# Three empty beats in the output projection of two tiles, and late gates multiplied two beats behind

## Chip, core and metric

One NeuronCore of a Trainium2 chip runs the whole program. The metric is the device time in microseconds (us) of one execution. It is shown as the median of three runs.

## What is computed

One decoder layer for a prompt of 512 rows and a sample group of 32 rows, with the same weights. Cut to what matters here:

```python
h = x * (1 + sc1) + sh1
z = h @ w_in                      # qa, fa, ia, ga, qb, kb, vb, qi, ki, wi, gate_a, gate_b
oa = hgrn2_recurrence(...)        # branch A
ob = sparse_attention(...)        # branch B: indexer, top-k keys, attention with T5 bias
merged = sigmoid(gate_a) * oa + sigmoid(gate_b) * ob
x = layer_norm(ALPHA * x + g1 * (merged @ w_out))
h2 = x * (1 + sc2) + sh2
x = layer_norm(ALPHA * x + g2 * peer_ffn(h2))
# peer_ffn: per row 8 heads x 16 experts out of 16384:
#   q = h2 @ w_q; scores against 2 x 128 sub keys; top 16 of each half; top 16 of the 256 pairs
#   out = sum_e g_e * gelu(u_tab[e] . h2) * v_tab[e]
```

## The kernel before

The program has blocks one after another; the last, from about 840 us to the end, is the shared block, and the change lies in it alone. The prompt is four tiles of 128 rows, in the code t = 0 to 3 (the third and fourth are t = 2 and t = 3), and the sample group is t = 4 (TILES).

In the shared block two kinds of work run side by side. One is the experts: 544 gathers ("jobs"), each of 128 rows of `peer_uv` with u and v side by side, 1 MB, issued by GpSimd (L1214) into a ring of nine buffers `uv` (RING). DVE takes the dot product of each job (L1640), ScalarE computes gelu and the gates and spreads them into `dg` (L1469 to L1481, a ring of eight), and PE adds the v halves up (`values`, L1257), which frees the buffer. Two jobs make a group, so there are 272 groups.

The other is the trunk for the next tiles, cut into small steps and laid out by hand on **beats**. Beat q of DVE and ScalarE is group q and then the steps in `beats[q]`; in beat q PE does `values(q - 1)` and then the same steps; GpSimd does its steps and then issues the gathers of group q + 4. Every engine goes through the beats in order, and only semaphores tie them together. `put(first, per, *steps)` lays steps on beats from `first` on, `per` to a beat.

For a tile t the steps are: `idx` (indexer), `top` (DVE, 32 rounds of two instructions on the scores) and `sel`; `att` (attention, seven parts); `y` (output projection `project`, L1327, eight pieces of 128 columns); `norm` (four parts); `flip`; `query` (18 steps: PE projects 128 columns, L1346, two steps on DVE searches the 16 best of 128 scores, L1710 to L1714, and with each second search does the pairs of a head, L1719 to L1728); `pick` (nine parts, DVE); `spread` (ScalarE's DMAs that bring experts and gates into the gathers' order). The stage of the sample group starts at beat S = 162 with `sset`, then `six` from 170 (indexer against cached keys, L1366 and L1370).

Weights for `y`, `query` and `late` come in chunks of 512 KB through a ring `wr` of six slots, loaded by SP in the order of use (`pieces_w`, L1077). Slots 3 to 5, the vectors, x1 and h2 lie over the buffers of the attention. So SP, before piece 3 of `y`, waits for the merge of the attention, loads five vectors (`vectors`, L1099 to L1105) and x (L1107), and only then the chunks of pieces 3, 4 and on. Before piece 0 of a tile it waits for `u_top` (the last search of the tile before), and issues `tile_loads` (bias 2 MB, q, gates; L1063 and L1058). In place of a piece 0 for the sample group it leaves the loop, and issues 64 key pages of 32 KB (L1153) and then `qipad` (L1166), for which `six` waits.

`late` (32 steps, two to a pair e, the last in beat 17): gates and q for the tiles behind the first are projected from `htb` (L1304), evicted by ScalarE into `stage` (L1528, L1530) and stored to HBM by SP (L1087 to L1094). For the pairs 9, 11, 13 and 15 DVE multiplies the sigmoid half with the silu half beside it (L1814) before it is stored; SP's `tile_loads` for t = 1 wait for the last store. The multiplication stands in the beat of the pair's second step.

Beats before, for t = 2 (t = 3): y 72 to 79 (126 to 133), norm 80 to 83 (134 to 137), flip 85 (139), query 86 to 103 (140 to 157), pick 104 to 112 (158 to 166), spread 113 and 114 (167 and 168). Around them: idx of t = 3 at 106 and 107, top 108 to 115, sel 116, att 117 to 125.

Of the kernel before, what the change touches and what calls it, by code (L numbers as in the profile page):

```python
# [48 lines left out]
PH, PK, TOPK = 8, 128, 16  # L49
# [3 lines left out]
LATE = 32  # L53
# [58 lines left out]
def program(nc, a, o):  # L112
# [12 lines left out]
    def sem(name):  # L125
        if name in stores:
            return stores[name]
        live.append(nc.alloc_semaphore(name))
        return live[-1]
# [18 lines left out]
    def bank(i, w=512, p=P, off=0):  # L148
        return PS[0:p, 512 * i + off:512 * i + off + w]
# [777 lines left out]
    z_ga, t_ga, b_ht, b_ev, b_mul = (sem(f"{k}") for k in ("z_ga", "t_ga", "b_ht", "b_ev", "b_mul"))  # L927
    b_sp = [sem(f"b_sp{i}") for i in range(3)]
    PAIRS = LATE // 2
    is_raw = lambda e: e >= PAIRS // 2 and e % 2 == 1  # L930
# [23 lines left out]
    def put(first, per, *steps):  # L954

        for i, s in enumerate(steps):
            beats[first + int(i / per)].append(s)

    def att(t):
        return [("att", t, p) for p in range(7)]  # L960

    def norms(t):
        return [("norm", t, k) for k in range(4)]

    def picks(t):
        return [("pick", t, k) for k in range(9)]

    def tile_steps(t):
        idx = [("idx", t, h) for h in range(IH)] if t else []
        tops = [("top", t, r) for r in range(KSEL_P // 8)] if t else []  # L970
        return idx, tops + [("sel", t, 0)], [("y", t, c) for c in range(KD)], [("query", t, n) for n in range(2 * PH + 2)]

    i0, s0_, y0, q0 = tile_steps(0)
    lates = [("late", 0, d) for d in range(LATE)]
# [10 lines left out]
            tail0.append(lates.pop(0))  # L985
    put(-1, 1e9, *s0_, *att(0), *y0, *norms(0), ("flip", 0, 0), ("h2r", 0, 0), ("h2r", 1, 0), *mixed_in, *tail0, ("spread", 0, 0), ("spread", 0, 1))
    put(0, 1, *lates)
    for t, b in ((1, 0), (2, 52), (3, 106)):
        ix, tp, ys, qs = tile_steps(t)
        put(b, 2, *ix)  # L990
        b1 = b + 2
        put(b1, 2 if t == 1 else 2, *tp)
        b2 = len(lates) + 3 if t == 1 else b1 + 9
        put(b2, 1 if t == 1 else 0.75, *att(t))
        b3 = b2 + (7 if t == 1 else 9)
        put(b3, 1.5 if t == 1 else 1, *ys)
        b4 = b3 + (6 if t == 1 else 8)
        put(b4, 1, *norms(t))
        b5 = b4 + (4 if t == 1 else 5)
        put(b5, 1, ("flip", t, 0))  # L1000
        put(b5 + 1, 1.5 if t == 1 else 1, *qs)
        b6 = b5 + (13 if t == 1 else 19)
        put(b6, 2 if t == 1 else 1, *picks(t))
        b7 = b6 + (5 if t == 1 else 9)
        put(b7, 1, ("spread", t, 0), ("spread", t, 1))
        put(max(b5 + 2, GT * t - HT + 1), 1, ("h2r", 2 * t, 0))
        put(32 * (2 * t) + 2, 1, ("h2r", 2 * t + 1, 0))
# [16 lines left out]
    for t in range(TILES):  # L1024
# [2 lines left out]
    put(NG, 1e9, ("fload", TILES, 0), *[("fin", TILES, k) for k in range(5)])  # L1027

    pieces_w = [(kind, t, k) for q in range(-1, NG + 1) for kind, t, k in beats[q]
                if kind in ("y", "late") or kind == "query" and k < 2 * PH]  # L1030
    use_at, slot_at, nth_at, before = {}, {}, {}, {}
    held, uses, nxt = [None] * WRING, [0] * WRING, 0
    for n, piece in enumerate(pieces_w):
# [14 lines left out]
    with nc.Block() as block:  # L1048
# [196 lines left out]
        def _(pe):  # L1245
# [51 lines left out]
            def late(d):  # L1297
                if d == 0:
                    pe.wait_ge(b_ht, 16)
                if d >= 2:  # L1300
                    pe.wait_ge(b_ev, 2 * (d - 1))
                w = chunk_in(("late", 0, d))
                for k in range(KD):
                    last = nc.tensor.matmul(bank(4 + d % 2, BW), w[:, k, :], htb[:, k, :], start=k == 0, stop=k == KD - 1)  # L1304
                last.then_inc(w_use, 1)

            def attend(t, p):
                if p < 4:
                    logits(H * t + 2 * p)
                    logits(H * t + 2 * p + 1)  # L1310
                if 1 <= p <= 4:
                    flip(H * t + 2 * p - 2)
                    flip(H * t + 2 * p - 1)
                if 2 <= p <= 5:
                    weighted(H * t + 2 * p - 4)
                    weighted(H * t + 2 * p - 3)

            def project(t, c):
                r = rowsof(t)
                if c == 0 and t < TILES:  # L1320
                    pe.wait_ge(t_merge, 2 * (t + 1))
                elif c == 0:
                    pe.wait_ge(s_merge, 2)
                w = chunk_in(("y", t, c))
                for k in range(KD):
                    lhs = mgt[:, k, :] if t < TILES else mgS[:, k, :]
                    last = nc.tensor.matmul(SPAN(0, P * c, P * c + P, r), lhs, w[:, k, :], start=k == 0, stop=k == KD - 1)  # L1327
                last.then_inc(w_use, 1)

            def flip_rows(t):  # L1330
                r = rowsof(t)
                pe.wait_ge(u_h2, t + 1)
                for k in range(KD):
                    last = nc.tensor.transpose(SPAN(4, P * k, P * k + r), h2[0:r, P * k:P * k + P], ident[0:r, 0:r])
                last.then_inc(u_tr, 1)
# [66 lines left out]
            def step(kind, t, k):  # L1402
                if kind == "idx":
                    n = IH * (t - 1) + k
                    if k == 0:
                        pe.wait_ge(t_add, H * t)
                        if t >= 2:
                            pe.wait_ge(u_top, 16 * t)
                    if n >= 2:
                        pe.wait_ge(t_rel, n - 1)  # L1410
                    nc.tensor.matmul(bank(n % 2, widths[t]), qi_s[:, k, P * t:P * t + P], ki_s[:, 0:widths[t]], start=True, stop=True).then_inc(t_ix, 1)
                elif kind == "att":
                    attend(t, k)
                elif kind == "late":
                    late(k)
                elif kind == "y":
                    project(t, k)
                elif kind == "flip":
                    flip_rows(t)
                elif kind == "query":  # L1420
                    query(t, k)
                elif kind == "six":
                    index_keys(t)
                elif kind == "smid" and t == 1:
                    pe.wait_ge(s_relw, 1)
                    for lo, hi in pieces:
                        last = nc.tensor.matmul(SPAN(3, lo, hi, ST), fold2[:, :], rels[:, lo:hi], start=True, stop=True)
                    last.then_inc(s_fold, 1)
                elif kind == "sk":
                    sample_keys(t)  # L1430
                elif kind == "smask":
                    pe.wait_ge(s_sels, 1)
                    for g in range(2):
                        for lo, hi in pieces:
                            last = nc.tensor.matmul(cols(g, lo, hi), expand[:, :], sels[:, lo:hi], start=False, stop=g == 1 or lo < PAST)
                        last.then_inc(s_sl, 1)
                elif kind == "sflip":
                    for g in range(2):
                        pe.wait_ge(s_norm, g + 1)
                        past, new = (0, PAST) if g == 0 else (ST, 0)  # L1440
                        for s in range(PAGES):
                            nc.tensor.transpose(SPAN(3 * g, P * s, P * s + P), ps_s[:, g, past + P * s:past + P * s + P], ident[:, :])
                        nc.tensor.transpose(bank(2 + 3 * g, P, ST), ps_s[:, g, new:new + ST], ident[:, :]).then_inc(s_tr, 1)
                elif kind == "sv":
                    sample_values(t)
# [6 lines left out]
            for q in range(-1, NG + 1):  # L1452
                if q >= 1:
                    values(q - 1)
                for s in beats[q]:
                    step(*s)

        @block.scalar
        def _(act):
# [70 lines left out]
                nc.scalar.activation(stage[:, e % 3, at:at + ST], bank(4 + d % 2, ST, P, 3 * P), fn, scale=sc).then_inc(b_ev, 1)  # L1530

            def step(kind, t, k):
                if kind == "late":
                    late(k)
                    return
                if kind == "idx":
                    n = IH * (t - 1) + k
                    act.wait_ge(t_ix, n + 1)
# [89 lines left out]
        def _(dve):  # L1628
# [172 lines left out]
            def step(kind, t, k):  # L1801
# [6 lines left out]
                    c.step(nc.vector.tensor_copy(selp[:, 0:P], causal[:, :]))  # L1808
                elif kind == "sel":
                    c.step(nc.vector.tensor_scalar(selp[:, 0:widths[t]], lg[:, 0, 0:widths[t]], MARK, NEG, ALU.not_equal, ALU.mult))  # L1810
                elif kind == "late" and k % 2 == 1 and is_raw(k // 2):
                    e = k // 2
                    dve.wait_ge(b_ev, 2 * (k + 1))
                    c.step(nc.vector.tensor_tensor(stage[:, (e - 1) % 3, :], stage[:, (e - 1) % 3, :], stage[:, e % 3, :], ALU.mult), b_mul)  # L1814
                elif kind == "att":
                    if k == 0:
# [108 lines left out]
```

## Time and profile before

| | |
|---|---|
| median of 3 runs | 2665.59 us (2662.75 to 2685.82) |
| profiled execution | 2674.75 us, span 2673.0 us |
| granted TensorE clock, mean | 0.817 |
| busy share PE, DVE, ACT, POOL | 72%, 54%, 22%, 27% |
| DMA moved | 811 MB, 303 GB/s over the span |

A row of a timeline is: start, duration, engine, line, operation, tiles written and read, count, and in brackets how long the engine was idle before it and who released it. PEclk is the granted clock of TensorE, 1.0 being 2.4 GHz. SPq is SP as an issuer of DMAs.

### The profile page before, as it was taken

The numbers are of one execution on the slowest core, as the hardware profiler recorded it, in microseconds if no ns is written. First come the engines' busy times: TensorE is split into PE (matmuls) and PEld (weight loads), VectorE is DVE, ScalarE is ACT, GpSimd is POOL, SyncE is SP. The second block draws the span as 40 slices with busy tenths as digits, with TensorE's granted clock in tenths as the row PEclk, the third lists the DMA queues.
The fourth block names the chain that finished last, engine by engine and source line by source line (L and its number), as shares of the span: only waits on it lengthen the run. The fifth ranks groups of instructions, "written<-read, shape, count | busy, mean of one in ns | idle before, by whom it ended". The sixth has DMA issues, their size and how long they took to land.

```text
span 2673.0 us, 26168 instructions
## 1 busy us (share of the span) xinstructions
PE 1914.2 (72%) x8208; PEld 1033.1 (39%) x8208; DVE 1446.2 (54%) x2953; ACT 578.3 (22%) x1902; POOL 718.8 (27%) x625
## 2 busy tenths in 40 slices
PE   5999995885597985575576766667645668849655
PEld 2877542554563433341142421324311223525311
DVE  1001016563372636489855899657954996343654
ACT  1010001111012543212322223322221113111221
POOL 0000002220102332423235333343433333333342
PEclk8999997675798997787788876879868787675779
DMA  9347311223657989999999999999999999999797
GB/s 316 128 164 272 111 29 34 57 67 133 214 166 255 380 318 350 419 391 352 368 374 420 408 401 396 356 393 419 404 366 346 399 383 410 384 373 387 278 408 308
DMA packets 213306, 811.06 MB, mean 303 GB/s; under 512 B 29705, under 2 KB 94057, under 8 KB 140210
## 3 DMA queue, kind: packets, MB, share of 16 engines
q0 software_dynamic: 81280, 589.48, 55.3%
q1 hardware_dynamic: 119954, 198.71, 21.6%
q10 hardware_dynamic: 11936, 21.22, 2.6%
q8 instruction: 67, 1.10, 0.2%
q14 instruction: 69, 0.57, 0.1%
HBM read 785.02 MB, written 26.66 MB: 304 GB/s over the span
## 4 chain that ended last, share of the span: by engine, by line
DMA 23%; PE 21%; DVE 17%; issue 8%; SPq 4%; POOL 2%; ACT 1%; ACTq 1%; DVEq 0%; POOLq 0%
DMA uv<-in_peer_uv,eidr 12%; PE PS L1257 7%; PE PS L1304 7%; DMA wr<-in_w_oq 5%; PE PS L1346 3%; DVE uv L1640 3%; DVE m L1670 2%; SPq L1153 2%; DVE sels L1671 2%; PE PS L1327 2%; DMA uv<-in_peer_uv,eid 1%; DMA vec<-mod_d 1%; DMA qbt<-mix_d 1%; SPq L1147 1%; PE PS L1398 1%
## 5 line engine op out<-in xcount | busy, mean ns | idle before, releaser
L1257 PE MATMUL PS<-uv,dg 128*32 128x512 f32 x2176 | 748.6, 770 | 447.5 <-ACT dg L1481 420.7
L1640 DVE CUSTOM_DVE_ANT_0 uv<-uv,h2r 128x1024 f32<-128x1024 f32 x544 | 674.4, 1240 | 448.5 <-DMA uv<-in_peer_uv,eidr 379.5
L1214 POOL DMA_INDIRECT uv<-in_peer_uv,eidr x512 | 572.3, 1118 | 1239.4 <-PE PS L1257 1006.6
L1257 PEld LDWEIGHTS PS<-uv,dg 128*32 128x32 f32 x2176 | 198.5, 128 | 862.3 <-ACT dg L1481 568.9
L1469 ACT ACTIVATE acts<-dots 128x2 f32<-128x2 f32 x272 | 55.3, 203 | 1112.8 <-DVE dots L1640 1088.5
L1346 PEld LDWEIGHTS PS<-h2T,wr 128*128 128x128 f32 x1280 | 170.8, 215 | 64.1 <-issue 60.4
L1304 PE MATMUL PS<-htb,wr 128*128 128x416 f32 x512 | 184.5, 516 | 0.0
L1346 PE MATMUL PS<-h2T,wr 128*128 128x128 f32 (+1 forms) x1280 | 182.1, 300 | 1.1 <-ACT h2T L1556 1.1
L416 PE MATMUL PS<-hT,wb 128*128 128x272 f32 (+1 forms) x672 | 159.2, 399 | 13.1 <-PEq L134 13.1
L416 PEld LDWEIGHTS PS<-hT,wb 128*128 128x128 f32 (+1 forms) x672 | 120.5, 180 | 54.8 <-issue 20.0
L1481 ACT ACTIVATE dg<-fold,wts 128x32 f32<-128x32 f32 x544 | 140.8, 305 | 0.0
L1304 PEld LDWEIGHTS PS<-htb,wr 128*128 128x128 f32 x512 | 95.3, 190 | 88.9 <-issue 88.9
L1475 ACT ACTIVATE wts<-acts,gater 128x1 f32<-128x1 f32 x512 | 122.8, 286 | 8.4
L411 PE MATMUL PS<-wb,hT 128*128 128x512 f32 (+3 forms) x320 | 113.0, 512 | 0.0
L1327 PE MATMUL PS<-wr,mgt 128*128 128x128 f32 x512 | 75.5, 312 | 45.7 <-DMA wr<-in_w_oq 44.2
L1327 PEld LDWEIGHTS PS<-wr,mgt 128*128 128x128 f32 x512 | 70.6, 223 | 68.1 <-DMA wr<-in_w_oq 50.8
L471 DVE TENSOR_TENSOR ga<-ga,sg 128x512 f32<-128x512 f32 x2 | 1.4, 691 | 170.0 <-ACT sg L449 170.0
L375 POOL DMA_DIRECT2D w_ada_p<-in_w_ada x16 | 8.5, 529 | 301.9 <-PE PS L384 242.2
L736 PE MATMUL PS<-vc,kd_t 128*128 128x512 f32 x64 | 53.5, 982 | 35.2 <-ACT kd_t L615 34.5
L411 PEld LDWEIGHTS PS<-wb,hT 128*128 128x128 f32 (+1 forms) x320 | 49.5, 174 | 64.0 <-issue 63.8
L684 DVE SCALAR_TENSOR_TENSOR st<-st,eb,PS 128x128 f32<-128x128 f32 x120 | 41.7, 348 | 54.9 <-PE PS L736 51.0
L573 POOL TENSOR_TENSOR vc<-v_s,ownchunk 128x512 f32<-128x512 f32 x32 | 33.1, 1039 | 111.3 <-PE PS L736 108.2
(271 smaller groups left out, 2002.5 us busy)
## 6 DMA issues: line engine op xcount, KB each, us to landing
wr<-in_w_oq SPq DMA_DIRECT2D x120, 512.0 KB, 10.6
wb<-in_w_in SPq DMA_DIRECT2D x15, 2048.0 KB, 10.2
w_ada_p<-in_w_ada POOLq DMA_DIRECT2D x16, 1024.0 KB, 8.0
wr<-in_w_late SPq DMA_DIRECT2D x32, 512.0 KB, 4.1
w_ada_b<-in_w_ada SPq DMA_DIRECT2D x8, 1024.0 KB, 20.9
h2r<-h_d ACTq DMA_DIRECT2D x32, 256.0 KB, 10.7
uv<-in_peer_uv,eidr POOLq DMA_INDIRECT x512, 14.2
vec<-mod_d SPq DMA_DIRECT2D x12, 512.0 KB
```

Of the source, the lines that this page charges most:

```text
L411: last = nc.tensor.matmul(bank(b0, ID + IH if kind == "kw" else 512, m), hT[:, k, lo:lo + m], rhs, **fl)
L416: last = nc.tensor.matmul(bank(b0 + half, N // 2, m), w[:, lo:lo + m], hT[:, k, N // 2 * half:N // 2 * (half + 1)], **fl)
L736: nc.tensor.matmul(bank(2 + t % 2), kd_t[:, h % 2, t, :], vc[:, t, :, :], start=True, stop=True).then_inc(r_ds, 1)
L1214: nc.gpsimd.indirect_dma_start(out=uv[j % RING][:, :], out_offset=None, in_=table, in_offset=bass.IndirectOffsetOnAxis(ids, 0)).then_inc(e ...
L1257: mm = nc.tensor.matmul(PS[ST * g:ST * g + ST, at:at + 512], dg[:, j % DR, :], uv[j % RING][:, D + 512 * half:D + 512 * half + 512], start ...
L1304: last = nc.tensor.matmul(bank(4 + d % 2, BW), w[:, k, :], htb[:, k, :], start=k == 0, stop=k == KD - 1)
L1327: last = nc.tensor.matmul(SPAN(0, P * c, P * c + P, r), lhs, w[:, k, :], start=k == 0, stop=k == KD - 1)
L1346: last = nc.tensor.matmul(bank(n % 2, r), w[:, k, :], h2T[:, k, 0:r], start=k == 0, stop=k == KD - 1)
L1469: nc.scalar.activation(acts[:, q % 2, :], dots[:, q % 2, :], ACT.Gelu).then_inc(e_act, 1)
L1475: nc.scalar.activation(wts[:, q % 2, j % GROUP:j % GROUP + 1], acts[:, q % 2, j % GROUP:j % GROUP + 1], ACT.Copy, scale=w).then_inc(e_wts, 1)
L1481: nc.scalar.activation(dg[:, j % DR, :], fold2[:, :], ACT.Copy, scale=wts[:, q % 2, j % GROUP:j % GROUP + 1]).then_inc(e_dg, 1)
L1640: c.step(nc.vector.tensor_tensor_reduce(out=uv[j % RING][:, 0:D], in0=uv[j % RING][:, 0:D], in1=h2r[:, q // HT % 2, g % 2, :], scale=1.0, ...
```

## The change

The pieces 0 to 2 of `y` stay where they are at t = 2 and t = 3; pieces 3 to 7 come three beats later, and the norm and all that is laid out from it (flip, query, pick, spread) also three beats later. For the last two `idx`, `top`, `att` and the sample stage keep their beats, since their beats are counted from a fixed one. DVE's product of the late gates is done two beats behind the eviction; for the last a step `("late", 0, 33)` is added in beat 19, in which PE, ScalarE and SP do nothing.

```diff
     put(0, 1, *lates)
+    put(len(lates) + 1, 1, ("late", 0, LATE + 1))
     for t, b in ((1, 0), (2, 52), (3, 106)):
...
-        put(b3, 1.5 if t == 1 else 1, *ys)
-        b4 = b3 + (6 if t == 1 else 8)
+        if t == 1:
+            put(b3, 1.5, *ys)
+        else:
+            put(b3, 1, *ys[:3])
+            put(b3 + 6, 1, *ys[3:])
+        b4 = b3 + (6 if t == 1 else 11)
         put(b4, 1, *norms(t))
...
     pieces_w = [(kind, t, k) for q in range(-1, NG + 1) for kind, t, k in beats[q]
-                if kind in ("y", "late") or kind == "query" and k < 2 * PH]
+                if kind == "y" or kind == "late" and k < LATE or kind == "query" and k < 2 * PH]
...
-                elif kind == "late":
+                elif kind == "late" and k < LATE:
                     late(k)
...
-                if kind == "late":
+                if kind == "late" and k < LATE:
                     late(k)
-                    return
...
-                elif kind == "late" and k % 2 == 1 and is_raw(k // 2):
-                    e = k // 2
-                    dve.wait_ge(b_ev, 2 * (k + 1))
+                elif kind == "late" and k % 2 == 1 and is_raw(k // 2 - 1):
+                    e = k // 2 - 1
+                    dve.wait_ge(b_ev, 2 * (k - 1))
                     c.step(nc.vector.tensor_tensor(stage[:, (e - 1) % 3, :], stage[:, (e - 1) % 3, :], stage[:, e % 3, :], ALU.mult), b_mul)
```

## Rows read from the trace of the kernel before

**Rows 1.** The page, span in 40 slices: busy tenths of PE and DMA.

```profile
PE   5999995885597985575576766667645668849655
DMA  9347311223657989999999999999999999999797
```

**Rows 2.** Windows at the projection of t = 2: busy, PEclk, DMA share, GB/s.

```profile
1380.00:1390.00 10.00, 0.00 (x0) 0.00 (x0) 2.61 (x6) 1.11 (x5) 1.91 (x2) 0.62 1.02 417
1390.00:1400.00 10.00, 9.62 (x46) 6.28 (x48) 3.26 (x5) 1.11 (x5) 1.89 (x2) 0.70 1.02 415
```

**Rows 3.** Waits of PE, 1340:1420 and 1700:1780 us: total, times, longest.

```profile
PE PS L1327 <- DMA wr<-in_w_oq: 10.9, 1, 10.9
...
PE PS L1327 <- DMA wr<-in_w_oq: 6.3, 3, 3.0
```

**Rows 4.** Timeline of the last late gates, 976 to 1014 us.

```profile
974.64 1.91 PE L1257 MATMUL PS<-uv,dg 128*32 128x512 f32 x8
976.48 5.85 PE L1304 MATMUL PS<-htb,wr 128*128 128x416 f32 x16
982.27 1.91 PE L1257 MATMUL PS<-uv,dg 128*32 128x512 f32 x8
983.05 1.02 DVE L1814 TENSOR_TENSOR stage<-stage 128x832 f32<-128x832 f32 x1 [17.49 <-ACT stage L1530]
...
987.54 0.59 SPq L1058 DMA_DIRECT2D qbt<-mix_d  x1
...
1013.71 2.08 PE L1272 MATMUL PS<-kTp,qbt 128*128 128x256 f32 x4 [17.86 <-DMA qbt<-mix_d]
```

**Rows 5.** Timeline of DVE in query steps of t = 2, from 1547 us.

```profile
1547.07 0.29 DVE L1710 MAX8 w<-s_r 128x8 f32<-128x128 f32 x1
...
1548.60 0.28 DVE L1714 FIND_INDEX8 i<-w,pk 128x8 uint32<-128x128 f32 x1
1548.91 1.23 DVE L1640 CUSTOM_DVE_ANT_0 uv<-uv,h2r 128x1024 f32<-128x1024 f32 x1
...
1553.90 0.23 DVE L1719 CAST i16f<-i 128x32 f32<-128x32 uint32 x1
...
1556.68 0.42 DVE L1726 FIND_INDEX8 pos<-top,cand 128x8 uint32<-128x256 f32 x1
```

**Rows 6.** The dots' line L1640 from 840 us to four ends: count, last start.

```profile
L1640 DVE CUSTOM_DVE_ANT_0 uv<-uv,h2r x208: 1224/1225/2331, 842.4 to 1562.8; 128x1024 f32<-128x1024 f32 x104
...
L1640 DVE CUSTOM_DVE_ANT_0 uv<-uv,h2r x235: 1224/1224/2331, 842.4 to 1646.8; 128x1024 f32<-128x1024 f32 x118
...
L1640 DVE CUSTOM_DVE_ANT_0 uv<-uv,h2r x315: 1224/1225/2331, 842.4 to 1913.7; 128x1024 f32<-128x1024 f32 x158
...
L1640 DVE CUSTOM_DVE_ANT_0 uv<-uv,h2r x322: 1224/1225/2331, 842.4 to 1930.9; 128x1024 f32<-128x1024 f32 x161
```

**Rows 7.** Windows by stage: length, PE, PEld, DVE, ACT, POOL busy, PEclk, DMA.

```profile
1453.00:1562.00 109.00, 79.97 (x428) 47.45 (x427) 88.10 (x259) 25.24 (x118) 40.34 (x37) 0.90 1.02 403
1562.00:1586.00 24.00, 17.11 (x46) 5.32 (x42) 23.00 (x45) 5.39 (x22) 12.17 (x10) 0.76 1.02 416
1586.00:1647.00 61.00, 30.64 (x68) 8.81 (x70) 58.79 (x99) 14.42 (x54) 17.54 (x16) 0.65 1.02 413
...
1808.00:1914.00 106.00, 79.31 (x428) 46.69 (x426) 87.79 (x259) 25.06 (x118) 37.83 (x36) 0.91 1.02 420
```

**Rows 8.** Timeline of SP's key pages and of PE behind them.

```profile
1919.13 39.88 SPq L1153 DMA_DIRECT2D kxa<-in_cache_ix  x32
1959.78 45.44 SPq L1153 DMA_DIRECT2D kxb<-in_cache_ix  x32
2005.26 0.58 SPq L1166 DMA_DIRECT2D qipad<-qipad  x1
...
2015.19 0.39 PE L1366 MATMUL PS<-ki_s,qiall 64*128 64x32 f32 x1 [21.59 <-DMA qipad<-qipad]
```

**Rows 9.** Longest wait of POOL, 1950:2100 us, and a window with DMA.

```profile
POOL uv L1214 <- PE PS L1257: 87.8, 21, 25.3
...
2000.00:2020.00 20.00, 4.81 (x12) 1.48 (x14) 4.93 (x8) 2.21 (x10) 0.00 (x0) 0.50 0.90 236
```

## The prediction

> **What bounds the kernel now.** I read four views. The first is the page's 40 slices [rows 1]: from slice 15 (about 1000 us) to the end the DMA row stands at 9 almost throughout while PE wanders between 4 and 9. So the shared loop is fed by DMA: each beat of the loop needs two gathers of 1 MB, and a ring of nine buffers limits how far they run ahead. The second view is the table by stretch around the waits that the change aims at [rows 2]: for 10 us at t = 2 PE does nothing at all, and in just these 10 us the DMA engines move 417 GB/s at a share of 1.02, and 415 GB/s in the next ten. The reader is to see that PE is idle and the bound is not. The third view is who waited for whom [rows 3]: PE waits for the weight chunks of the projection 10.9 us at t = 2 and 6.3 us at t = 3, together 17.2 us. The fourth is the timeline at 1919 to 2015 us [rows 8, 9]: there SP issues 64 key pages one after another, and PE, GpSimd and at last DMA stand still until it is through.
>
> **The change, part by part.**
>
> Three empty beats between the third and fourth piece. They remove no instruction and no byte. PE reaches the fourth piece about three beats later, when the chunk has landed. What PE does in the time gained is its sums over gathered rows, which free buffers, so GpSimd can issue gathers sooner. But the transfers in front of them are the same as before (five vectors, x and the chunks), and the engines are full [rows 2]. A gather issued earlier only queues longer. So I price the removed wait at 0. Its bounds are 0 and the full 17.2 us [rows 3].
>
> The Trainium skill ("Perfetto Trace Analysis", section Identifying the Most-Contended Engine) says that occupancy misleads for DMA, because there are 16 engines, and that the utilisation of HBM should be read. By that rule a share of 1.02 would leave the whole 17.2 us open. The same skill ("DMA: Bandwidth & Descriptors", Specifications) gives 435 GB/s as the fabric's ceiling and about 358 GB/s as the limit of HBM for a core; this trace shows 417, above the second, so the measurement decides and the first leaves some 4%. The bytes per second speak for 0 as the share does.
>
> The three beats are paid back later. Everything behind them (norms, flip, 18 query steps, nine pick steps, spread) moves by three beats, at t = 2 from 80-114 to 83-117, at t = 3 from 134-168 to 137-171. The steps of the next stage (idx and top at 106-116, att at 117, sset at 162, six at 170) stay. So I ask which of the moved work meets a stretch that has no room.
>
> At t = 2 it is DVE. In the query beats before 1562 us DVE is busy 88 of 109 us and waits for gathers; from 1562 to 1586 it is busy 23.0 of 24, and from 1586 to 1647 it is busy 58.8 of 61 [rows 7]. These last two are beats 103 to 116. The dots are two to a beat and in order, so number 207 and 208 are beat 103, at 1562 us, and number 235 is the first of beat 117, at 1646.8 us [rows 6]. After the change the work of the query steps 14, 15 and 16 comes into this full stretch. One search of 16 is 1548.60 + 0.28 - 1547.07 = 1.8 us, the pairs of a head are 1556.68 + 0.42 - 1553.90 = 3.2 us [rows 5]. The three steps hold three searches and one set of pairs: 3 x 1.8 + 3.2 = 8.7 us. The stretch from 1562 us that took 84 us takes 93. Behind it comes att (DMA not full, time set by the engines' chain) and then DMA again at its limit, so nothing gives the 8.7 us back. Bounds: 0 (DVE turns the 3.4 us of gaps and the lighter beats to use) and 13 (8.7 plus one wait: idx 0 at 106 needs the last search, which now falls in the same beat; PE waits there for two dots and a search, 2.5 + 1.8 = 4.3 us). I take 8.7, since DVE had under 5% of gaps. SP's loads for tile t = 3 wait for the same search; they start at about 1585 instead of 1566 us, and att needs them after 1650, so they cost nothing.
>
> At t = 3 it is SP. It may issue the key pages only after the last search of t = 3, as the buffers overlay. That search is in beat 157 and moves to 160. The 64 pages run from 1919.1 to 2005.2 us, 86 us or 1.35 us each, then comes qipad, which lands at 2015.2 us, and PE, in beat 170 since 1993.6, has waited 21.6 us for it [rows 8]. GpSimd waits 25.3 us and DMA falls to 236 GB/s and a share of 0.90 [rows 9]. Neither SP's rate nor PE's place in beat 170 depends on the change, so SP's later start goes fully into this wait. The dots of beat 157 start at 1913.7 us (number 315) and the second dot of beat 160 at 1930.9 (number 322), less one dot of 1.2: 16.0 us for three beats [rows 6]. From this I take about 2.4 us: some of the weight bytes are already behind in the beats that were moved, and the last few pages are issued while DMA is quiet. That leaves 13.6 us. In these the nine buffers are full already and DMA has nothing to carry, so they are lost. Bounds: 7 (if the pages go at 1.2 us each once DMA is quiet) and 20 (three beats at the pace of the query beats, 106 us for 17 [rows 7], 6.2 us, and a little more). The longer idle time costs PE's clock nothing that matters, since PE is not what bounds the stage behind it.
>
> The late gates. DVE multiplied in the beat of the eviction and waited for it, the last time 17.5 us [rows 4]. Now it multiplies two beats on and does dots in between. PE is without a gap in these beats (1.91 us of sums and 5.85 us of projection, one behind the other, every 7.6 us) [rows 4], so no time comes of DVE's freedom until the last one. There the product at 983.05 us starts the stores, then the loads of the next tile at 987.5, and these end PE's wait of 17.9 us at 1013.7 [rows 4]. The product now stands behind the dots of beats 18 and 19, each 1.23 us and a gap [rows 5], 4 x 1.25 = 5 us. DVE has 17.5 us of free time for them, if the gathers have landed. I expect the product at 983 to 986 us and the first sums after it 2 to 3 us sooner; both ends meet at the same wait. Price 0, bounds -3 and +3. The order of the wr ring changes only by dropping a piece that never existed.
>
> The sum: 0 + 8.7 + 13.6 + 0 = 22.3 us. The profiled execution took 2674.8 us with a span of 2673.0, so it would take 2697. It is 9.2 us above the median of the runs shown, 2665.6, and on that the same sum gives **2688 us**, 0.8% slower.
>
> **The rivals.** (a) Only the key pages cost, and DVE finds room at t = 2: 2665.6 + 13.6 = 2679. For it speaks DVE's idle time before 1562, against it that this idle time is waiting for gathers. (b) Nothing changes: both moves are absorbed, or the removed waits of 17.2 us pay for them: 2666 to 2671. (c) Faster: DMA is not the limit at the projection, because what fills it there could have been carried in quieter time. GpSimd's gathers then start earlier by the whole wait, 17.2 us come off, and with every later event moving along, the key pages too, the losses of 22.3 us are only partly seen. This gives 2648 if none is seen. It decides if the beats after 1400 us come at least 10 us sooner than before. Against it stand 415 and 417 GB/s [rows 2]. The Trainium skill's rule on occupancy, above, speaks for this rival. (d) The DVE stretch costs its upper bound, 13, the pages 20 and the gates 3: 2702.
>
> **How the numbers follow.** Forecast 0.36, (a) 0.24, (b) 0.18, (c) 0.12, (d) 0.10. The range reaches from just under (b) to (d): 2663 to 2702. A measurement of this kernel can tell about 1% from no change, so faster means under 2639 and slower over 2692. (c) at its price is inside 1%; only with something added does it pass, 0.06. Slower are (d) and the upper part of the forecast, whose own range is 2678 to 2698: 0.10 + 0.18 = 0.28. Within 1%: 0.66.
>
> **What would show it.** PE's waits on the chunks at t = 2 and 3 gone, with the DMA share still at 1.0 and about 415 GB/s in these beats and the dots of beat 83 at the same time as before. The first dot of beat 117 about 9 us later against the dot of beat 103. The first key page 14 to 25 us later than 1919, and PE's wait for qipad at 35 us instead of 21.6. No DVE wait for the late gates before the last, and the wait for qbt near 1014 us within 3 us. The forecast is wrong if the dots come sooner after the projection than before, or if the wait for qipad doesn't grow.

## The result and the profile after

| | before | after |
|---|---|---|
| median | 2667.3 us (15 runs) | 2691.6 us (15 runs) |
| ratio | | 1.0086, 95% interval 1.0065 to 1.0107 |
| profiled execution | 2674.8 us | 2694.4 us |

The changed kernel is 0.9% slower (24.3 us by the medians, 22.9 us by the ratio, 19.6 us between the two profiled executions); 2688 us was forecast. Where a ratio is turned into us below, it is taken of 2667 us. Below, beats are followed by the start of their first dot, as in [rows 6]; beat q has the dots number 2q + 1 and 2q + 2.

The page of the changed kernel, the 40 slices of [rows 1]:

```profile
PE   4999995875697965775566665657735667949666
DMA  8347201124657989999999998899998999999797
```

Slices 24, 25 and 30, counted from 0 (1615 to 1750 and 2019 to 2086 us) are new places with less than a full DMA row: the first two take in the end of the stretch in which DVE sets the pace and the attention behind it, the third takes in PE's wait for qipad.

The projection at t = 2, windows as in [rows 2], and the waits of PE from 1340 to 1420 us and from 1700 to 1790 us as in [rows 3]:

```profile
1380.00:1390.00 10.00, 3.83 (x8) 1.07 (x8) 3.70 (x6) 1.79 (x9) 1.97 (x3) 0.55 1.02 420
1390.00:1400.00 10.00, 6.05 (x14) 2.04 (x16) 3.13 (x5) 1.53 (x8) 1.89 (x2) 0.67 1.02 416
```

```profile
PE PS L1262 <- ACT dg L1486: 24.9, 8, 5.4
...
PE PS L1262 <- ACT dg L1486: 19.1, 4, 6.3
PE PS L1262 <- issue: 15.7, 2, 11.6
```

The waits of 10.9 and 6.3 us for the chunks are gone. DMA moves 420 and 416 GB/s where it moved 417 and 415. PE now waits for `dg` instead: ScalarE writes `dg` from the dots, and the dots wait for gathers.

The stretch around the projection and the one behind it, dot to dot, from beat 75 to 83 and from 83 to 103, with the columns of [rows 7]; the first pair is of the kernel before, the second of the changed one:

```profile
1379.00:1438.00 59.00, 33.14 (x143) 17.04 (x142) 26.36 (x42) 11.62 (x43) 19.25 (x17) 0.76 1.02 419
1438.00:1562.00 124.00, 89.46 (x458) 50.70 (x456) 98.35 (x272) 28.73 (x133) 51.92 (x43) 0.89 1.02 405
```

```profile
1377.00:1432.00 55.00, 32.35 (x141) 15.97 (x141) 19.51 (x32) 8.85 (x40) 16.10 (x16) 0.81 1.02 418
1432.00:1562.00 130.00, 90.59 (x444) 49.37 (x440) 97.37 (x247) 30.46 (x131) 56.98 (x45) 0.84 1.02 406
```

The dots of beat 83 come 5.3 us sooner than before (1432.3 against 1437.7 us); 2.1 us of this the profile had at beat 75 already, 3.2 us are won between the two. By beat 103 it is all given back, and 2.6 us more: from beat 75 to 103 it takes 185.2 us against 182.6.

The late gates, a timeline as in [rows 4]:

```profile
981.71 1.03 DVE L1818 TENSOR_TENSOR stage<-stage 128x832 f32<-128x832 f32 x1 [2.25 <-ACT stage L1535]
...
990.59 0.58 SPq L1063 DMA_DIRECT2D qbt<-mix_d  x1
...
1011.80 2.07 PE L1277 MATMUL PS<-kTp,qbt 128*128 128x256 f32 x4 [22.35 <-DMA qbt<-mix_d]
```

DVE waits 2.25 us instead of 17.49 for the last product. The end of PE's wait for q comes 1.9 us sooner, 1.3 of which the profile had at the product already.

The dots of beats 103, 117, 119, 121, 174 and 175 of the changed kernel, as in [rows 6], and then the same four that [rows 6] does not have, of the kernel before:

```profile
L1644 DVE CUSTOM_DVE_ANT_0 uv<-uv,h2r x207: 1224/1225/2346, 841.4 to 1561.9; 128x1024 f32<-128x1024 f32 x104
...
L1644 DVE CUSTOM_DVE_ANT_0 uv<-uv,h2r x235: 1224/1225/2346, 841.4 to 1657.6; 128x1024 f32<-128x1024 f32 x118
...
L1644 DVE CUSTOM_DVE_ANT_0 uv<-uv,h2r x239: 1224/1225/2346, 841.4 to 1678.3; 128x1024 f32<-128x1024 f32 x120
...
L1644 DVE CUSTOM_DVE_ANT_0 uv<-uv,h2r x243: 1224/1225/2346, 841.4 to 1690.4; 128x1024 f32<-128x1024 f32 x122
...
L1644 DVE CUSTOM_DVE_ANT_0 uv<-uv,h2r x349: 1224/1225/2505, 841.4 to 2020.7; 128x1024 f32<-128x1024 f32 x175
...
L1644 DVE CUSTOM_DVE_ANT_0 uv<-uv,h2r x351: 1224/1225/2505, 841.4 to 2047.7; 128x1024 f32<-128x1024 f32 x176
```

```profile
L1640 DVE CUSTOM_DVE_ANT_0 uv<-uv,h2r x239: 1224/1224/2331, 842.4 to 1664.6; 128x1024 f32<-128x1024 f32 x120
...
L1640 DVE CUSTOM_DVE_ANT_0 uv<-uv,h2r x243: 1224/1224/2331, 842.4 to 1676.7; 128x1024 f32<-128x1024 f32 x122
...
L1640 DVE CUSTOM_DVE_ANT_0 uv<-uv,h2r x349: 1224/1225/2331, 842.4 to 2011.6; 128x1024 f32<-128x1024 f32 x175
...
L1640 DVE CUSTOM_DVE_ANT_0 uv<-uv,h2r x351: 1224/1225/2331, 842.4 to 2030.4; 128x1024 f32<-128x1024 f32 x176
```

Beat 103 comes 0.4 us later (1561.9; before, number 208 at 1562.8 less one dot of 1.3 us). Beat 117 comes 10.8 us later, beat 119 13.7, beat 121 13.7. Then the distance falls to 9.1 us at beat 174 and jumps to 17.3 at beat 175. By windows as in [rows 7] DVE is busy 90.4 of 96 us from 1562 to 1658, where before it was 81.8 of 85, and the share of DMA falls from 1.02 to 0.92 in the second window:

```profile
1562.00:1588.00 26.00, 17.47 (x54) 6.45 (x55) 23.62 (x71) 6.55 (x27) 5.92 (x7) 0.70 1.01 410
1588.00:1658.00 70.00, 35.33 (x82) 10.12 (x78) 66.74 (x108) 14.63 (x55) 22.77 (x20) 0.65 0.92 354
```

SP and PE at the key pages, a timeline as in [rows 8], and then a window as in [rows 9]:

```profile
1948.28 39.41 SPq L1158 DMA_DIRECT2D kxa<-in_cache_ix  x32
1988.45 40.75 SPq L1158 DMA_DIRECT2D kxb<-in_cache_ix  x32
2029.26 0.58 SPq L1171 DMA_DIRECT2D qipad<-qipad  x1
...
2032.53 0.39 PE L1371 MATMUL PS<-ki_s,qiall 64*128 64x32 f32 x1 [33.64 <-DMA qipad<-qipad]
```

```profile
2020.00:2040.00 20.00, 7.47 (x26) 2.09 (x26) 1.23 (x2) 0.00 (x0) 1.88 (x2) 0.59 0.29 60
```

PE waits 33.6 us instead of 21.6. The first page goes 29 us later, but qipad lands only 17.3 us later: the 64 pages take 81.0 us instead of 86.1, and qipad 3.3 us from issue to PE's start instead of 9.9.

### The profile page after: what moved, and what is told of

Read it like the earlier page. It is cut to its first block, busy times and chain, and to the rows that moved or that the text cites. A ratio compares the mean times of both kernels' runs of the same rounds, so it can differ in the third digit from the quotient of the medians.

```text
span 2692.6 us, 26168 instructions
## 1 busy us (share of the span) xinstructions
PE 1917.1 (71%) x8208; PEld 1035.1 (38%) x8208; DVE 1447.0 (54%) x2953; ACT 578.2 (21%) x1902; POOL 706.8 (26%) x625
## 4 chain that ended last, share of the span: by engine, by line
DMA 24%; PE 22%; DVE 13%; issue 8%; SPq 7%; POOL 2%; ACT 1%; ACTq 1%; DVEq 0%; POOLq 0%
DMA uv<-in_peer_uv,eidr 15%; PE PS L1262 7%; PE PS L1309 7%; PE PS L1351 3%; SPq L1166 3%; DMA wr<-in_w_oq 2%; DMA vec<-mod_d 2%; DVE uv L1644 2%; SPq L1152 2%; DMA uv<-in_peer_uv,eid 1%; SPq L1158 1%; PE PS L1332 1%; DVE m L1674 1%; DMA kvr<-in_cache_v 1%; DMA qbt<-mix_d 1%
## 5 line engine op out<-in xcount | busy, mean ns | idle before, releaser
L1219 POOL DMA_INDIRECT uv<-in_peer_uv,eidr x512 | 561.4, 1096 | 1274.9 <-PE PS L1262 1030.8
```

Source lines behind the costliest of these rows:

```text
L1219: nc.gpsimd.indirect_dma_start(out=uv[j % RING][:, :], out_offset=None, in_=table, in_offset=bass.IndirectOffsetOnAxis(ids, 0)).then_inc(e ...
```

## The experiments

**The parts one by one.** `e1` makes only the change of the gates. It was expected:

> The kernel before with the change of the late gates alone. Theory A (the gates are worth little, because PE is without a gap in those beats and the last product keeps its time; in the changed kernel the dots of beat 40 came 2.1 us sooner): 0 to 4 us faster, 2665 us. Theory B (the gates are part of the loss, through later stores): 5 us slower or more.

Measured: 2668.4 us, ratio 1.0005 (0.9983 to 1.0027). The gates are worth nothing that can be measured (Theory A).

`e2` makes the gap and the shift at t = 2 alone:

```diff
-        put(b3, 1.5 if t == 1 else 1, *ys)
-        b4 = b3 + (6 if t == 1 else 8)
+        if t != 2:
+            put(b3, 1.5 if t == 1 else 1, *ys)
+        else:
+            put(b3, 1, *ys[:3])
+            put(b3 + 6, 1, *ys[3:])
+        b4 = b3 + (6 if t == 1 else 11 if t == 2 else 8)
```

> Gap and shift at t = 2 alone, gates as before. Theory A (three query steps move into beats 103 to 116, where DVE has no idle time): dots of beat 117 about 10 us later, the whole 9 to 14 us slower, about 2679 us; the wait for qipad stays at about 22 us. Theory B (only the key pages cost): within 3 us of before.

Measured: 2686.2 us, ratio 1.0065 (1.0041 to 1.0090), 17 us slower. The dots in its trace:

```profile
L1644 DVE CUSTOM_DVE_ANT_0 uv<-uv,h2r x207: 1224/1225/2332, 842.0 to 1564.4; 128x1024 f32<-128x1024 f32 x104
...
L1644 DVE CUSTOM_DVE_ANT_0 uv<-uv,h2r x235: 1224/1225/2332, 842.0 to 1659.4; 128x1024 f32<-128x1024 f32 x118
...
L1644 DVE CUSTOM_DVE_ANT_0 uv<-uv,h2r x243: 1224/1225/2332, 842.0 to 1691.3; 128x1024 f32<-128x1024 f32 x122
```

From 103 to 117 it is 95.0 us against 85.3 before, from 117 to 121 31.9 against 29.9. PE's wait for qipad is 21.0 us, as before. So most of the loss of the changed kernel is at t = 2 (Theory A, though the time passed its 9 to 14 us).

`e3` has the same diff with t == 3 in place of t == 2:

> Gap and shift at t = 3 alone. Theory A: dots of beat 117 unchanged, first key page 16 us later, the wait for qipad grows from 22 to 34 us, the whole 4 to 12 us slower (in the changed kernel the dots lost 8 us between beats 174 and 175, but had won some 6 us between 163 and 174). Theory B (the whole wait counts): 13 us or more slower. Theory C (t = 2 is the only cause): within 3 us.

Measured: 2670.7 us, ratio 1.0007 (0.9987 to 1.0028). The time is that of Theory C (and its interval also allows the lower part of Theory A); the trace is not. PE's wait grew as Theory A had it:

```profile
1931.40 39.16 SPq L1157 DMA_DIRECT2D kxa<-in_cache_ix  x32
1971.33 41.79 SPq L1157 DMA_DIRECT2D kxb<-in_cache_ix  x32
2013.17 0.58 SPq L1170 DMA_DIRECT2D qipad<-qipad  x1
...
2016.44 0.39 PE L1370 MATMUL PS<-ki_s,qiall 64*128 64x32 f32 x1 [33.98 <-DMA qipad<-qipad]
```

The first page goes 12.3 us later than in [rows 8], the pages are through 7.9 us later, and PE starts only 1.2 us later (2016.4 against 2015.2). That PE waits 12.4 us longer comes mostly of its being there sooner, at 2016.4 - 34.0 = 1982.4 instead of 1993.6. The dots say the same:

```profile
L1644 DVE CUSTOM_DVE_ANT_0 uv<-uv,h2r x243: 1224/1225/2342, 841.0 to 1674.7; 128x1024 f32<-128x1024 f32 x122
...
L1644 DVE CUSTOM_DVE_ANT_0 uv<-uv,h2r x349: 1224/1225/2354, 841.0 to 2004.5; 128x1024 f32<-128x1024 f32 x175
...
L1644 DVE CUSTOM_DVE_ANT_0 uv<-uv,h2r x351: 1224/1225/2354, 841.0 to 2032.2; 128x1024 f32<-128x1024 f32 x176
```

From 121 to 174 329.8 us against 334.9 before, so 5.1 us won; from 174 to 175 27.7 against 18.8, so 8.9 lost; together 3.8 us, inside the interval of the times. The reading of this is that the gathers go first while the pages wait, and that the pages go in the time in which PE stands still; no run takes the two apart.

**The gap without the move, and the move without the gap.** `e4` keeps norm and all behind it where they were:

```diff
-        put(b3, 1.5 if t == 1 else 1, *ys)
+        if t == 1:
+            put(b3, 1.5, *ys)
+        else:
+            put(b3, 1, *ys[:3])
+            put(b3 + 5, 2, *ys[3:])
```

> Two empty beats before the fourth piece at t = 2 and t = 3, then the pieces two to a beat, so that norm and all behind it keep their beats; gates as before. Theory A (DMA is full, the removed wait is worth nothing): within 3 us of before, with PE's waits on the chunks nearly gone. Theory B (the removed wait pays its length): 10 to 17 us faster.

Measured: 2670.2 us, ratio 1.0006 (0.9985 to 1.0026). Theory A: 12 of the 17.2 us of waits are gone, and at most 4 us are won. At t = 2 PE doesn't wait for a chunk any more; at t = 3 one wait of 5.2 us is left:

```profile
PE PS L1261 <- ACT dg L1485: 20.7, 7, 5.4
...
PE PS L1331 <- DMA wr<-in_w_oq: 5.2, 1, 5.2
```

`e5` is the counterpart, the pieces at one a beat as before and only `b4` three beats later:

```diff
-        b4 = b3 + (6 if t == 1 else 8)
+        b4 = b3 + (6 if t == 1 else 11)
```

> The eight pieces of y stay at one a beat from their old beat, as before, and only norm and what follows is laid three beats later at t = 2 and t = 3; gates as before. Theory A (all the cost is in what was moved, none in the gap): like the changed kernel, 15 to 27 us slower than before, PE's waits on the chunks back at 10.9 and 6.3 us. Theory B (the gap and the move act together, the gap winning something): slower than the changed kernel by the 17 us of waits.

Measured: 2696.6 us (6 runs), ratio 1.0100 (1.0073 to 1.0126), about the changed kernel's ratio, so Theory A; the waits for the chunks are back (7.9 and 5.5 us). So the gap neither wins nor costs, and the cost is in what was moved. The same two runs show where the 3 us at beat 83 come from: from beat 75 to 83 it is 58.7 us with the gap alone (`e4`) and 56.2 with the move alone (`e5`), where kernels without the move show 56.9 to 58.8 and those with it 54.2 to 56.2. They come with the steps that left these beats, not with PE's wait.

**The moved searches.** `e8` is the changed kernel with the query steps laid closer, so that the last is in its old beat:

```diff
-        put(b5 + 1, 1.5 if t == 1 else 1, *qs)
-        b6 = b5 + (13 if t == 1 else 19)
+        put(b5 + 1, 1.5 if t == 1 else 1.2, *qs)
+        b6 = b5 + (13 if t == 1 else 16)
```

> The changed kernel with the 18 query steps at 1.2 a beat, so that the last is at its old beat (103 and 157) and pick and spread keep their old beats; gap and norm stay moved. Theory A (the cost is the searches that moved into the beats in which DVE has no idle time, and the spread that moved into the beats of the attention): dots of beat 117 within 3 us of before, the whole within 4 us of before. Theory B (DVE's work as such, or a later start of the queries): half the loss or more stays, 10 us slower or more.

```profile
L1644 DVE CUSTOM_DVE_ANT_0 uv<-uv,h2r x207: 1224/1225/2391, 843.6 to 1557.6; 128x1024 f32<-128x1024 f32 x104
...
L1644 DVE CUSTOM_DVE_ANT_0 uv<-uv,h2r x235: 1224/1225/2391, 843.6 to 1643.0; 128x1024 f32<-128x1024 f32 x118
```

From 103 to 117 it takes 85.4 us, as before (85.3): the loss in this stretch is gone, and from beat 75 to 103 too it is 182.9 us, near the 182.6 of before. The time was 2677.0 us, ratio 1.0036 (1.0011 to 1.0060), so 3 to 16 us above before are left, which neither theory had: more than the 4 us of A, and at its middle just short of the 10 of B. The trace shows the dots never more than 2 us behind those of before up to beat 232 (0.6 us there) and further behind only after. This rest stays open; one thing that could make it is the clock of the last queries (below).

**The spread.** In `e9` the gap is at t = 2 alone, as in `e2`, and the second part of `spread` is put in beat 120 instead of 117. Of its diff this is the part that differs from `e2`:

```diff
-        put(b7, 1, ("spread", t, 0), ("spread", t, 1))
+        put(b7, 1, ("spread", t, 0))
+        put(b7 + (4 if t == 2 else 1), 1, ("spread", t, 1))
```

> Gap and shift at t = 2 alone, as before, but the second part of spread in beat 120, where no step of the attention stands, instead of 117. Theory A (in beat 117 ScalarE waits for the stores' landing, 8 to 9 us, with the attention's exponentials queued behind it): dots of beat 121 no later against beat 117 than in the kernel before, where the run with the gap at t = 2 had lost 1.9 and the changed kernel 2.9 us. Theory B (the attention is slowed by something else): the same 2 to 3 us lost.

The place in the changed kernel, timeline of ScalarE (ACTq is ScalarE as an issuer of DMAs) in beat 117:

```profile
1660.76 0.52 ACT L1486 ACTIVATE dg<-fold,wts 128x32 f32<-128x32 f32 x2
1665.72 0.33 ACTq L1577 DMA_DIRECT2D eidr<-eid_d  x1
...
1669.52 0.69 ACTq L1577 DMA_DIRECT2D gater<-gate_d  x1
1670.29 1.28 ACT L1493 ACT_TABLE_LOAD   x1 [9.02 <-issue]
```

ScalarE waits from 1661.3 to 1665.7 for the stores' landing and issues eight loads until 1670.2; behind them stand the exponentials of the attention's first part. In the run `e9`:

```profile
L1645 DVE CUSTOM_DVE_ANT_0 uv<-uv,h2r x235: 1224/1225/2311, 844.9 to 1663.2; 128x1024 f32<-128x1024 f32 x118
...
L1645 DVE CUSTOM_DVE_ANT_0 uv<-uv,h2r x243: 1224/1225/2311, 844.9 to 1693.3; 128x1024 f32<-128x1024 f32 x122
```

From 117 to 121 it takes 30.1 us, as before (29.9), against 31.9 in `e2` and 32.8 in the changed kernel. Over all profiles this stretch takes 29.7 to 30.7 us where the spread is not in beat 117, and 31.8 to 32.8 where it is. So the spread in the attention's beat is worth about 2 us. The one time of `e9`, 2692.6 us, is too little to show this in the whole, and it is no sign of it either (`e2` has 2686.2).

**The wait for qipad.** `e6` is the changed kernel and `e7` the kernel before, both with

```diff
-    put(S + 8, 1, *[("six", b, 0) for b in range(NB)])
+    put(S + 12, 2, *[("six", b, 0) for b in range(NB)])
```

> The changed kernel with the eight steps six at two a beat from beat 174 instead of one a beat from 170. Theory A (the longer wait for qipad cost about 4 us net, since the gathers that compete less with the key pages come earlier): the wait of 33.6 us falls to about 10, the whole 4 to 10 us faster than the changed kernel, 2682 to 2687 us. Theory B (the wait counts in full): 20 us faster than the changed kernel.

> The kernel before with the same move of the steps six. Theory A: the wait of 21.6 us is gone, the whole 3 to 8 us faster than before, 2660 to 2664 us. Theory B (the wait counts in full): 17 us faster or more. Theory C (the wait is free): within 2 us.

Measured: `e6` 2679.5 us, ratio to the kernel before 1.0027 (1.0009 to 1.0046); `e7` 2668.5 us, 0.9988 (0.9965 to 1.0010), which is Theory C. `e6` is 12 us faster than the changed kernel by the medians and 16 by the ratios, more than its trace accounts for (7 us between beats 117 and 200). It keeps the whole shift at t = 2 (95.0 us from beat 103 to 117) and stands only 2 to 12 us above the kernel before. So what the shift at t = 2 costs lies low in the interval of `e2`, or moving `six` wins more behind this shift than in the kernel before; which of the two stays open, and Theory A of `e6`, 4 to 10 us faster than the changed kernel, is passed too. In neither did the wait for qipad go as expected (25.1 us in `e6`, where 10 were expected), as `e7` shows:

```profile
2003.25 0.58 SPq L1166 DMA_DIRECT2D qipad<-qipad  x1
...
2033.19 0.39 PE L1366 MATMUL PS<-ki_s,qiall 64*128 64x32 f32 x1 [21.48 <-DMA qipad<-qipad]
```

SP issues qipad at the same time as in [rows 8], but with PE going on and the gathers behind it, it takes 29.9 us to PE's start instead of 9.9. PE waits as long as before, four beats further on.

`e10` and `e11` take qipad out of the last place in SP's order, in the kernel before and in the changed one:

```diff
-            for b in range(NB):
+            for b in range(NB // 2):
                 key_pages(b)
             sp.wait_ge(s_pad, 1)
             sp.dma_start(qipad[ID:P, :, :, :], qipad[0:ID, :, :, :]).then_inc(s_qp, 16)
+            for b in range(NB // 2, NB):
+                key_pages(b)
```

> The kernel before, with SP issuing qipad after half of the key pages instead of behind all 64. In the runs so far qipad landed 3.3, 9.9 and 29.9 us after its issue, with DMA quiet, half full and full of gathers. Theory A (PE's wait comes of qipad standing last in SP's order, and it costs only the DMA time that lies idle in it, some 9 us by the bytes per second): PE's wait before six gone or under 5 us, dots of beat 181 about 6 to 9 us earlier against those of beat 168, the whole 5 to 9 us faster, about 2660 us. Theory B (the wait costs its full 21.6 us): 15 us or more. Theory C (it is free, since key pages then compete): within 2 us.

> The changed kernel with the same move of qipad. Theory A (the longer wait in the changed kernel cost about 4 us on top of the 9): 10 to 13 us faster than the changed kernel, 2679 to 2682 us, so that what stays above the kernel before is the loss at t = 2, some 14 us against the same kernel without the change. Theory B: 25 us or more faster than the changed kernel.

Measured: `e10` 2670.3 us, ratio 1.0017 (0.9989 to 1.0044); `e11` 2690.0 us (6 runs), 1.0084 (1.0053 to 1.0116). Theory A fell in both. In `e10` PE's wait before `six` is 1.4 us and nothing is won: the dots of beat 181 come 8.4 us later against those of beat 168, where 6 to 9 us sooner were expected. In `e11` PE still waits 14.1 us for qipad, and then DVE 23.2 us for the load named below. The rows of `e10` show where it went:

```profile
PE PS L1372 <- DMA kxb<-in_cache_ix: 1.4, 1, 1.4
...
2065.17 0.42 DVE L1794 TENSOR_TENSOR mgS<-mgS,gaS 128x256 f32<-128x256 f32 x1 [23.28 <-DMA gaS<-mix_d]
...
2060.00:2080.00 20.00, 6.26 (x22) 1.96 (x24) 12.62 (x35) 4.25 (x16) 2.06 (x2) 0.51 0.51 148
```

The next loads that SP issues behind the key pages (gaS among them) are needed by DVE in beat 178, and DVE waits 23.3 us for them. DMA is at half share there, as it was idle in part in [rows 9]. Taken from qipad, the wait stands at the next load of SP's row that is needed. None of these versions is faster than the kernel before by more than its interval.

**The clock of the last queries.** `e12` is the kernel before with no edit:

> The kernel before once more, nothing edited, for its granted clock in the queries of the sample group (beats 236 to 243), which took 82 us at 0.58 in its first profile and 66 to 86 us at 0.76 to 0.58 in the others. Theory A (this differs from execution to execution): another clock than 0.58 and a stretch shorter by 5 us or more. Theory B (the kernel sets it): 0.58 and 82 us again.

Windows over beats 236 to 243, the first of the kernel before, the second of `e12`, the third of `e4` (a mean clock between 0.5 and 1.0 is one that stood at each of the two levels, 1.2 and 2.4 GHz, for part of the stretch):

```profile
2431.00:2513.00 82.00, 71.30 (x295) 46.55 (x294) 29.46 (x80) 11.24 (x54) 17.77 (x18) 0.58 0.83 318
```

```profile
2432.00:2509.00 77.00, 66.53 (x328) 44.35 (x326) 29.24 (x80) 11.44 (x55) 19.80 (x20) 0.68 0.89 342
```

```profile
2432.00:2498.00 66.00, 55.03 (x305) 35.61 (x304) 30.23 (x81) 11.24 (x54) 18.43 (x18) 0.76 1.02 405
```

Theory A. The same program got 0.58 and 0.68 in two executions, and the stretch took 82 and 77 us; over all kernels of this case it took 66 to 86. Of the 14 profiles five show 0.58 to 0.60 and 82 to 86 us (the kernel before, the changed one, `e8`, `e9` and `e11`), the others 0.66 to 0.76 and 66 to 78 us. In the changed kernel it was 0.60 and 86 us, so the two profiles differ here by some 4 us, of which 2 are left at the end: little of the 19.6 us between them. The medians are another matter. The profile before was 7.5 us above its median and the changed kernel's only 2.8 above its own, so the changed kernel (and `e8`, whose profile has its median) may be slow in this stretch more often than the kernel before. One or two profiles of a kernel can't tell, and this stays open.

## Why the forecast was right, point by point

**The removed wait, priced at 0: right.** `e4` takes it away with nothing moved and stands at 1.0006, `e5` leaves it and costs the full loss. The reason given held too: DMA is full beside the idle PE, and its bytes per second did not rise by more than 3 GB/s. Rival (c) is refuted by `e4`. One sign named for the forecast failed all the same: the dots of beat 83 were to come at the same time, sooner ones were to show it wrong, and they came 5.3 us sooner, 3.2 of them within the projection. That isn't the removed wait, as `e4` and `e5` show; the sign didn't allow for the norms that left these beats. The Trainium skill's rule ("Perfetto Trace Analysis", Identifying the Most-Contended Engine) would have left the 17.2 us open on the share alone. The trace agrees with reading the bytes: 415 to 420 GB/s with or without the wait.

**DVE at t = 2, priced at 8.7 us with an upper bound of 13: the mechanism right, the term too small.** DVE's busy time from beat 103 to 117 rose from 81.8 to 90.4 us, 8.6 us, just the three steps that were counted. The stretch itself grew by 10.4 us, the rest being gaps, 1.7 us of them DVE's wait for idx ("DVE lg L1685 <- ACT rel L1545" in the waits), which PE starts only behind the search of the same beat; this was named but kept for the bound. The 2.6 us more from beat 75 to 103 were not in the sum; In `e8`, where the last query step is back in its beat, they are gone; DMA is at its full share there before and after, and why it takes longer is not shown. What was missed is a queue: `spread` was listed among the moved work, but not that its second part holds ScalarE for 9 us and now stood ahead of the exponentials, about 2 us more (`e9`). From beat 75 to 121 that makes 14.1 us in `e2` and 15.8 in the changed kernel; the times of `e2` give 17 with an interval of 11 to 24, and `e6` speaks for the lower end.

**SP at t = 3, priced at 13.6 us: wrong.** The step that failed is "Neither SP's rate nor PE's place in beat 170 depends on the change, so SP's later start goes fully into this wait", and after it "DMA has nothing to carry, so they are lost". PE's wait grew as forecast (35 us said, 33.6 and 34.0 measured), and the length of the wait told nothing of its price. In `e3` PE's place in beat 170 did depend on the change: PE stood there 11.2 us sooner. SP's rate and qipad's landing changed too (the pages took 81.8 us instead of 86.1, the landing 3.3 instead of 9.9), so a start 12.3 us later moved PE's start by 1.2 us. What it cost is 3.8 us by the trace of `e3` and 2 us by its ratio, with an interval of -3.5 to +7.5. The lower bound of 7 was too high for the middle of either.

**The gates, priced at 0: right.** `e1` at 1.0005; in the changed kernel the product came at 981.7 us instead of 983.1 and the wait for q ended 1.9 us sooner, within the 3 us given. SP's loads went out 3 us later all the same, and landed sooner.

**The sum: right in part by luck.** The 22.3 us met 0.86% of 2667, which is 22.9. What it is made of is another: some 14 to 17 us at t = 2 and 2 to 4 at t = 3. A term too small by 5 to 8 us and one too large by 10 to 12 came near to cancelling. Rival (a), which had DVE find room and only the pages cost, had it the wrong way round.

## What to carry to other kernels

Where steps are laid on beats by hand, a gap costs nothing where it stands, if the bound is elsewhere, as here; its price is paid where the moved steps meet steps that stay, so list for each later beat which engine has no idle time left, and look at what an issuing engine waits for ahead of its compute. A wait's length is not its price: if the transfer that ends it shares full DMA engines with work that goes on meanwhile, ask how much DMA time lies idle in it, and whether the next load in the same queue would simply be the next wait.

## What the runs showed that was not expected

The copy of qipad landed, to PE's start, in 3.3, 9.9 and 29.9 us after its issue, with the gathers at rest, running out, and in full flow. PE in the queries of the sample group ran at a mean granted clock of 0.58 to 0.76 of full speed, differing for one program between executions (0.58 and 0.68), and the stretch took 86 us at 0.60 and 66 us at 0.76; a good part of the spread of a kernel's single times (2656 to 2686 us for the kernel before) may lie there, which was not tried by itself. Moving `six` four beats on took 12 us or more off the changed kernel and nothing clear off the kernel before; the trace shows where 7 of them come from, the rest is open.
